# A gated three-branch block with a 32-expert mixture: TensorE's experts in loops over pairs

### What does this kernel compute?

```python
h2 = rms_norm(x1, norm2_g)                       # (256, 1024)
logits = h2 @ w_router + b_router                # 32 experts
top_w = softmax(top_4(logits)); combine = scatter of top_w
for e in range(32):
    a = clamped_swiglu(h2 @ w_up[e] + b_up[e])   # w_up[e]: 1024 x 2048
    out += combine[:, e] * (a @ w_down[e] + b_down[e])   # w_down[e]: 1024 x 1024
return x1 + out
```

### What does the change do?

PE's items 3 to 14 and 17 to 30 run in two loops on the core (`pe.Fori`), each trip working two items with ring slots and wait counts for the pair: slots 0 to 5 then 6 to 11, and a load count of 16q + 16 in trip q, held in a register. The first loop makes 6 trips (q = 1 to 6), the second 7 (q = 8 to 14). Items 1, 2, 15 and 16, and 31 and 32, stay written out. The list work moves from item 12 to item 15, on DVE too, whose two loops now have 14 and 16 trips; `SEED_ITEM` stays 16. The wait for the row loaded apart is now in every first item of the first loop's trips. SP's stream isn't touched.

```diff
-LIST_ITEM = 12
-SEED_ITEM = 16
+LIST_PAIR = 7
+LIST_ITEM, SEED_ITEM = 2 * LIST_PAIR + 1, 2 * LIST_PAIR + 2
...
-            for n in range(1, NEXP - 1):
-                slot_of, loads = place(n)
-                up_stage(n, slot_of, loads, first_item=n == 1, rows_apart=n == RING // CHUNKS + 1,
-                         list_item=n == LIST_ITEM)
-                if n > 1:
-                    scatter(n - 1, n == 2)
-                if n == SEED_ITEM:
+            def place_in_pair(q, second):
+
+                chunks = range(CHUNKS * second, CHUNKS * (second + 1))
+                return list(chunks), [16 * q + 16] * CHUNKS
+
+            def item(n, slot_of, loads, opening=False, seeding=False, listing=False, **special):
+                up_stage(n, slot_of, loads, list_item=listing, **special)
+                if not special.get("first_item"):
+                    scatter(n - 1, opening)
+                if seeding:
                     seed_x1()
                 gather(n + 1)
-                if n == LIST_ITEM:
+                if listing:
                     pe.wait_ge(meta_ready, 1)
                 turn_activation(n)
                 turn_weights(n)
...
+            item(1, *place(1), first_item=True)
+            item(2, *place(2), opening=True)
+            with pe.Fori(1, LIST_PAIR) as q:
+                item(2 * q + 1, *place_in_pair(q, 0), rows_apart=True)
+                item(2 * q + 2, *place_in_pair(q, 1))
+            item(LIST_ITEM, *place(LIST_ITEM), listing=True)
+            item(SEED_ITEM, *place(SEED_ITEM), seeding=True)
+            with pe.Fori(LIST_PAIR + 1, NEXP // 2 - 1) as q:
+                item(2 * q + 1, *place_in_pair(q, 0))
+                item(2 * q + 2, *place_in_pair(q, 1))
```

### What does the profiler show before the change?

One profiled execution on the slowest core, in us unless ns is written; L12 is line 12 of the kernel. 1 busy time (PEld: TensorE's weight loads), 2 busy tenths in 40 slices (PEclk: granted clock), 3 DMA queues, 4 the chain that ended last, 5 costly groups with the idle time before them and its releaser, 6 DMA issues.

```text
span 1190.5 us, 13562 instructions
## 1 busy us (share of the span) xinstructions
PE 1130.7 (95%) x5611; PEld 535.8 (45%) x5611; DVE 384.8 (32%) x707; ACT 275.6 (23%) x430; POOL 81.5 (7%) x99
## 2 busy tenths in 40 slices
PE   8999999999999999999999999998999999999986
PEld 7879988885333333333333333332333333333332
DVE  5767775553322222222322212222222222222212
ACT  6765364442111211111111202111111111111001
POOL 6424350000000000000000000000000000000000
PEclk9999999999999999999999999999999999999999
DMA  7564549998999999999999999999999999999995
GB/s 257 170 219 149 159 164 375 376 352 317 424 425 428 425 428 427 426 427 426 427 427 427 427 428 426 427 427 427 426 427 428 426 426 429 424 429 426 427 426 209
DMA packets 51610, 449.99 MB, mean 378 GB/s; under 512 B 4626, under 2 KB 4754, under 8 KB 26852
## 3 DMA queue, kind: packets, MB, share of 16 engines
q1 hardware_dynamic: 50080, 447.76, 90.9%
q10 hardware_dynamic: 1476, 1.42, 0.4%
HBM read 448.12 MB, written 1.05 MB: 377 GB/s over the span
## 4 chain that ended last, share of the span: by engine, by line
PE 65%; DMA 21%; SPq 8%; DVE 3%; issue 1%; another core or an unknown queue 1%; ACT 1%; POOL 0%; DVEq 0%; POOLq 0%; ACTq 0%
PE aux L1751 23%; DMA ring<-w_up_dram 17%; PE acc L1551 14%; PE aux L1826 12%; SPq L490 8%; DMA ring<-w_down_dram 4%; PE aux L1646 3%; PE acc L1544 3%; PE acc L1734 2%; PE aux L1658 1%; PE aux L1781 1%; PE aux L1808 1%; DVE pick_w L1207 1%; DVE w_lo L938 1%
## 5 line engine op out<-in xcount | busy, mean ns | idle before, releaser
L1751 PE MATMUL aux<-ring,xgT 128*64 128x512 f32 x2048 | 459.6, 596 | 38.4 <-DMA ring<-w_up_dram 37.6
L1751 PEld LDWEIGHTS aux<-ring,xgT 128*64 128x64 f32 x2048 | 143.1, 137 | 326.3 <-issue 246.6
L1826 PE MATMUL aux<-ring,aT 128*64 128x512 f32 x992 | 225.0, 595 | 0.9 <-DMA ring<-w_down_dram 0.9
L1287 DVE TENSOR_SCALAR glu<-aux 128x512 f32<-128x512 f32 x32 | 22.1, 691 | 381.9 <-PE aux L1751 381.9
L938 DVE TENSOR_TENSOR w_lo<-raw,w_hi 128x1024 fp32r<-128x1024 f32 x80 | 102.1, 1299 | 50.6 <-ACT w_hi L700 50.5
L1826 PEld LDWEIGHTS aux<-ring,aT 128*64 128x64 f32 x992 | 66.8, 136 | 113.4 <-issue 107.9
L882 ACT ACTIVATE sig<-glu 128x512 f32<-128x512 f32 x32 | 20.2, 630 | 402.4 <-DVE glu L1287 402.4
L700 ACT ACTIVATE w_hi<-raw 128x1024 fp32r<-128x1024 f32 x80 | 83.9, 1059 | 87.7 <-PE acc L1551 59.4
L891 ACT ACTIVATE y_hi<-aux,slot_w 128x512 fp32r<-128x512 f32 x31 | 21.3, 687 | 247.2 <-PE aux L1826 247.2
L1551 PE MATMUL acc<-w_hi,hT_hi 128*128 128x512 f32 x188 | 76.2, 405 | 1.3 <-DVE hT_lo L950 1.3
L1551 PE MATMUL acc<-w_lo,hT_hi 128*128 128x512 f32 x188 | 73.9, 393 | 0.0
(11 more groups left out here) (326 smaller groups left out, 1051.7 us busy)
## 6 DMA issues: line engine op xcount, KB each, us to landing
ring<-w_up_dram SPq DMA_DIRECT2D x127, 2048.0 KB, 48.4
ring<-w_down_dram SPq DMA_DIRECT2D x64, 2048.0 KB, 48.0
raw<-w_in_dram SPq DMA_DIRECT2D x25, 1024.0 KB, 5.3
raw<-w_branch_dram SPq DMA_DIRECT2D x6, 1024.0 KB, 6.3
raw<-w_kv_dram SPq DMA_DIRECT2D x4, 1024.0 KB, 5.0
raw<-w_out_dram SPq DMA_DIRECT2D x4, 1024.0 KB, 5.5
ring<-w_up_dram SPq DMA_DIRECT2D x2, 1024.0 KB, 5.1
x<-x_dram SPq DMA_DIRECT2D x2, 512.0 KB, 4.7
```

Source lines behind the costliest of these rows:

```text
L1751: ins = nc.tensor.matmul(bank[64 * half:64 * half + 64, :], xgT[:, k], w_rows[:, c0 + half * W:c0 + (half + 1) * W], start=(k == 0), stop= ...
L1826: ins = nc.tensor.matmul(bank[64 * half:64 * half + 64, :], turned[:, j, 64 * ff_half:64 * ff_half + 64], w_rows[:, half * W:(half + 1) * ...
```

### How fast was the old version?

| what | value |
|---|---|
| median of 3 runs | 1191.28 us |
| span of the profiled execution | 1190.5 us |
| first part and routing, until the first expert product | about 280 us |
| PE busy | 1130.7 us, 95% |
| PE weight loads (overlapping) | 535.8 us, 45% |
| DVE busy / ACT busy / POOL busy | 384.8 / 275.6 / 81.5 us |
| bytes moved by DMA | 449.99 MB, 378 GB/s over the span |

### What did the forecast say?

The prediction took the weight stream, delayed by instruction page fetches on its slowest DMA engine, to bound the kernel. Span 1190.5 - 4.6 = 1185.9, plus 0.8 to the runs' median, gave 1186.7 us, range 1184.8 to 1193.5.

### Did it help?

The edit hardly moved the run time (-0.29%).

The changed kernel takes 1188.42 us (median of 6 runs, 1188.21 to 1189.15), the kernel before beside it 1191.66 us: 3.2 us less, a ratio of 0.9971 (95% interval 0.9961 to 0.9981). Run twice more beside the experiments, it gave 0.9964 (0.9951 to 0.9978) and 0.9972 (0.9962 to 0.9983). The forecast was 1186.7 us, 4.6 us less, within a range of 1184.8 to 1193.5. The direction and the mechanism held; the gain was forecast 1.4 us too large, and the time itself 1.7 us too low.

The account below looks back on a forecast made before the run.

Parts of the forecast that it names:

- The stream sets the end, PE's own time doesn't: From about 640 us PE waits for weight chunks, with 2.9 us to spare per item; last chunk's landing plus tail ends it.
- Every eighth page hits the last engine, 1.53 us: From item 3 on, one instruction page fetch in eight delays the slowest DMA engine 1.53 us: four hits, two seen.
- 22 pages go: Loops remove 22 written-out items, some 22 pages, from PE's code: q8 falls from 45 to 23 packets.
- Loop pages stay: PE's pair body, three pages touched, stays in instruction memory and isn't fetched again at jumps back; chance 0.66.
- Eight places in PE's memory: Fetches going round eight engines were taken to speak for eight page places in PE's instruction memory, more than three.
- The jump: Jump and register work per pair: 0.1 to 2.4 us, taken as 1 us, costed at nothing under 5.9 us spare.
- The list work from 12 to 15 costs nothing: List work's 2.7 us of PE joins item 16's 3.6: 6.3 us over two items with 5.9 spare, nothing at the end.
- Gain 3 x 1.53 = 4.6 us: Hits on the slowest engine fall from 4 to 1, gaining 4.6 us; bounds 3.1 to 6.1.
- The step from span to time, 0.8 us: The runs' median was taken to stand 0.8 us above the profiled span, turning 1185.9 into 1186.7 us.
- Jumps back fetch again: Rival: each of 11 jumps back in PE's loops brings four pages, 1195.5 us, or three, 1193.4; chance 0.17.
- As many fetches as now: Rival: jumps bring about two pages each, or the last engine is hit as often as before: 1191.3 us; chance 0.13.
- PE becomes the pace: Rival: jumps in the second loop cost PE over 5.9 us a pair, say 8: 1199 us or more; chance 0.04.

Follow-up runs that it names:

- The skipped pages: Kernel before, plus a never-run block of some 260 PE instructions, jumped over, behind each of items 17 to 30: 1194.39 us, ratio 1.0025.
- a body of seven pages: Changed kernel with list work and `x1` sum at item 2, one loop of 4 trips with 6 items each, items 27 to 30 written out: 1190.75 us.
- The kernel with the lists late: Changed kernel with one loop of 13 pair trips over items 3 to 28, list work at item 29, `x1` sum at item 30: 1186.30 us.
- the kernel with the list at 15: Kernel before, PE still written out, with only the list work moved from item 12 to item 15: 1191.76 us, ratio 1.0002.
- the 8-item body: Changed kernel with list work and `x1` sum at item 2, one loop of 3 trips with 8 items each, items 27 to 30 written out: 1195.74 us.

### Why was the prediction right, and where it was off?

- *The stream sets the end, PE's own time doesn't.* Right. PE's busy time is the same in both windows, 11 jumps back and 111 instructions more changed nothing at the end, and the whole gain stands at the landing of the last chunk.
- *Every eighth page hits the last engine, 1.53 us.* Right, and seen in full in the landing records: four steps of 1.53 to 1.55, and eight engines hit, eight not. The two unseen hits, inferred by the step of eight, are there. The skipped pages confirm the price without any loop.
- *22 pages go.* Right to the packet: 45 to 23 in all, 31 to 9 from item 3 on.
- *Loop pages stay.* Right. For DVE's loop it was argued; for PE it is now shown, up to a body of seven pages. "Eight places in PE's memory" was an inference. It fits both bodies, the seven pages and one ahead that stay and the nine and one that don't, but no run shows the number.
- *The jump.* I took 1 us a pair and hid it. Hiding it was right: in 334:700, where PE sets the pace, its only waits are 13 for `pick_w`, 2.3 us in all, none at a jump. PE's branches back take 207 ns:

```profile
L1871 PEldq FUSED_REGOPS  x7: 41/41/41, 707.4 to 1056.9; - x7
L1871 PEldq ALU_OP  x7: 32/32/32, 762.4 to 1115.4; - x7
L1871 PEldq COMPARE_BRANCH  x7: 76/207/209, 762.5 to 1115.5; - x7
```

- *The list work from 12 to 15 costs nothing.* Right, measured by itself at 1.0002.
- *Gain 3 x 1.53 = 4.6 us, and its place: span 1185.9.* The last chunk's products start at 1174.06, forecast near 1173.4, and the tail is 0.3 us longer. The changed kernel's profile has 1186.9, and its five other executions lie at spans of 1186.0 to 1186.4. The forecast of the span was thus 0.1 to 1.0 us too low. One cause could have been counted: I took it that the last engine is hit once among the nine pages that stay, but 22 = 14 + 8, so two hits on one engine before the last chunk were to be had, and in the changed kernel's profile that engine (behind from 334 us on) brought page 22 at 1163 us and was last. The lags of 4.07, 3.16 and 3.77 us in the changed kernel's three profiles show how much this moves between executions. The kernel with the lists late, where by the count no engine has two, gains 5.2 us over the kernel before.
- *The step from span to time, 0.8 us.* This one failed, and it holds 1.4 of the 1.7 us by which the time was forecast too low. The executions of the changed kernel have both figures, and their time lies 2.2 us above their span (1189.15 and 1186.9, 1188.21 and 1186.0); those of the kernel before, taken beside the experiments, lie 2.1 to 2.3 us above. With 2.2 us the profiled execution of the kernel before stands for a time of 1192.7, about 1 us above that kernel's median. So the gain of 4.6 us was counted from an execution that had more to lose than most, and then 0.8 was put on top where 2.2 belonged: 1185.9 + 2.2 = 1188.1 would have been 0.3 us from the measured 1188.42. The landing records agree. The lag varies from one execution to the next, 1.5 to 2.3 us at 307 us, and at the last chunk 8.16 us in the profile of the kernel before against 6.84 in the kernel with the list at 15, whose median is the same. In the former the engine that was behind at item 3 also brought pages 16, 24, 32 and 40.
- *The rivals.* "Jumps back fetch again" is what the 8-item body does, with ten pages a jump. That its 1195.74 lies near this rival's 1195.5 is chance: 3 of its 4.3 us over the kernel before are the lists' place, and for the 4 pages that it has more than that kernel the rival's price gives 0.8. "As many fetches as now" is out, with 23 packets and a gain clear of the noise, though its second way was at work in part: the last engine was hit twice. "PE becomes the pace" never came near: PE still waits for chunks 26 times in 720:1120. The rivals' 1 us for PE at a jump whose page is gone was too low; it is 2.2 to 2.4, or 6.0 to 6.3 for the sequencer.

### What carries over to other kernels?

When a weight stream keeps all DMA engines busy to the end, look at what else travels on them: instruction pages of a written-out program are bytes too. Here they fell to one engine at a time, at 1.53 us each, and the slowest engine's lag grew from 2.00 us to 8.16 and was not recovered. Loops whose bodies stayed in the instruction memory took them from 45 to 23, with branches back of 0.2 us and no wait at one in 334:700; count the pages of the body, and count for each engine how many pages are left. Put extra work of the consumer where the producer has the longest queue of transfers outstanding, not where the loop structure is tidiest: the list work and the sum of `x1` cost 3 us at item 2, where a chunk landed 10 to 13 us after its issue, and nothing at items 12 to 16, where it landed 42 to 52 us after.

### What was not expected of the hardware?

- 16 KB on one engine cost it 1.53 us of the stream. At the stream's rate, 427 / 16 = 26.7 GB/s for one engine, the bytes alone take 0.61 us; the page costs two and a half times that. The packet itself took 1.0 us (1.6% of 16 engines in 4 us); what makes up the other 0.5 us no run shows.
- PE brought each page of its code that it didn't hold, skipped or not, one by one: 19, 21, 23, 27, 33, 35, 45 and 59 packets were each as counted from the code, at 256 instructions a page (14 blocks of 128 products and their 128 weight loads brought 14 pages), and 49 lies in the 45 to 49 expected for the 8-item body.
- Once a jump's target was gone, every page of the body was brought again, ten for a body of nine, and the branch took 6.0 to 6.3 us, of which the array stood 2.2 to 2.4.
